# A two-layer hybrid decoder step on one core: the attention contexts of sample b - 1 move from behind page pair 3 to behind page pair 5 of sample b

## The chip, the core and the metric

The kernel runs on one core of a Trainium2 chip. The metric is the device time of one execution in microseconds (us), as a median over executions. The engines are TensorE (PE, with its weight loads listed as PEld), VectorE (DVE), ScalarE (ACT), GpSimd (POOL) and SyncE (SP), which here only issues DMAs.

## What is computed

One inference step of a decoder with two layers, for a prompt of 256 tokens and for 8 samples of one new token each. In every layer four head groups work side by side: a state space scan, a matrix memory, latent attention over a paged cache, and cross attention into 256 memory tokens. The change touches the two attentions of the 8 samples. A sample's cache is 16 pages of 128 positions, each position a latent of 256 numbers and a rotary key of 64:

```python
past_lat = cache_mla_latent[l, page_table].reshape(bs, past_len, KV_RANK)
past_kr = cache_mla_krope[l, page_table].reshape(bs, past_len, MLA_ROPE)
...
k_nope = rms_norm(jnp.einsum('bkr,rhd->bkhd', all_lat, lp['w_uk']), lp['kn_nope_g'])
...
s = (jnp.einsum('bqhd,bkhd->bhqk', qn, k_nope)
     + jnp.einsum('bqhr,bkr->bhqk', qr, k_rope)).astype(jnp.float32) * scale
...
p = jax.nn.softmax(s, axis=-1).astype(lat.dtype)
ctx = jnp.einsum('bhqk,bkc->bqhc', p, lat)
```

So for each sample the keys of all 2048 positions are formed from the latents (for their norms), the scores are taken, a softmax runs over all of them, and the probabilities weight the same latents: that last product is the context.

## The kernel before, in words

Every engine runs a program written out by hand, and the engines meet only at semaphores; the order of work on an engine is the order of its code. A layer first projects prompt and samples together and works off the prompt; then comes the stage that the change touches, in which the 8 samples go through one after another (line 794 on: sample 0, a loop over samples 1 to 6, sample 7).

**PE in a sample** goes through 8 page pairs g = 0 to 7 (`sample`, L531). Page pair g means `turn(g + 1)`, four transposes of the next pair's latents into one PSUM bank (L497), and `keys(g)`, 16 matmuls that form the keys of two pages (L510) and one for their rotary scores (L514). At g = 7 the turn is that of the *next* sample's first pair, and ahead of it PE waits at L541 until all pages of the next sample have landed. A turn also waits until ACT has copied the turn before it out of the bank, and the keys of page j wait until ACT has squared page j - 2. Somewhere in sample b stands the `context` (L517 on) of sample b - 1: it waits for the softmax sums (`p_sum`), and then runs the sums (L523), 16 products of probabilities with latents (L525) and 8 for the memory values (L528). At its end it signals `cx_mm`.

**ACT in a sample** copies the turn (L886), copies raw scores (L893) and squares the keys (L896) of each page. Behind the squares of page 3 stand the exponentials of the softmax of sample b - 1 (L905 to L907), so the copy of turn 3 stands behind them.

**DVE in a sample** sums the squares of each page (`key_sum`, L1113), and between these sums, at fixed pages j, it does everything else:

```python
if j == 7:
    context_out(l, before, 1 - u)
...
if j == 6:
    dve.wait_ge(*rows_in(l, 16 * b + 16))
    mem_scores(l, b, u)
if j == 8:
    dve.wait_ge(*decayed(l, b + 1))
    update(l, b, u, 0)
if j == 10:
    update(l, b, u, 1).then_inc(rows_used.sem, 1)
if j == 11 and not more:
    gated()
```

`context_out` (L1182 to L1187) waits for `cx_mm`. ACT can square page j only when page j - 2 has been summed. `gated` (last sample only) prepares what the layer's last norms need (L1043, L431).

**The latents** lie in two buffers, lat0 for even samples and lat1 for odd ones. The context of sample b - 2, which PE runs during sample b - 1, is the last reader of the buffer into which the latents of sample b go. SP's loop for sample b therefore waits for it:

```python
sp.wait_ge(*cx_mm(l, b - 1))
load_values(l, b - 1)
load_latents(u, places)
```

Counts of `cx_mm` start at two, so this waits for the context of sample b - 2. `load_values` is one DMA of 512 KB (L276) and `load_latents` 16 DMAs of 128 KB (L273). Behind them in SP's queue stand the states of sample b (L280, L281), its memory keys (L287, free once `mem_scores` of b - 1 is done), its rows (L290, free once `update` of b - 1 is done), then 16 register loads of page numbers and the 16 rotary DMAs (L269) of sample b + 1.

Of the kernel before, what the change touches and what calls it, by code (L numbers as in the profile page):

```python
# [103 lines left out]
def build(nc, d):  # L104
    ctx = ExitStack()
    with ctx:
# [302 lines left out]
        def _(pe):  # L409
# [82 lines left out]
            def turn(l, b, u, g):  # L492

                pe.wait_ge(*t_sb(l, 8 * b + g))
                for q in range(2):
                    for c in range(2):
                        last = nc.tensor.transpose(ps[:, 0, (2 * q + c) * P:(2 * q + c + 1) * P],  # L497
                                                   latb[u][:, 2 * g + q, c * P:(c + 1) * P], ident)
                last.then_inc(t_mm.sem, 1)

            def keys(l, b, u, g):

                pe.wait_ge(*t_sb(l, 8 * b + (g + 1)))
                for q in range(2):
                    j = 2 * g + q
                    pe.wait_ge(*k_sq(l, PAGES * b + (j - 1)))
                    at = 2 * u
                    for half in range(2):
                        for c in range(2):
                            last = mm(ps[:, 1 + 2 * (j % 2) + half, 0:258], latT[:, g % 2, q, c, :],  # L510
                                      wk[:, 2 * c + half, at:at + 258], start=c == 0, stop=c == 1)
                    last.then_inc(k_mm.sem, 1)

                mm(ps[:, 5 + u, 8 * g:8 * g + 8], kr[:, u, g, :],  # L514
                   qrs[:, bass.ds(b, 1), :].rearrange("p o h -> p (o h)"), start=True, stop=True).then_inc(pair_mm.sem, 1)

            def context(l, b, u):  # L517

                pe.wait_ge(*p_sum(l, b + 1))
                pe.wait_ge(*cx_out(l, b - 1))  # L520
                pe.wait_ge(*mv_in(l, 16 * b + 16))
                at = 32 * u
                mm(ps[:, 7, at:at + 8], ones, sm[:, u, 16:24], start=True, stop=True)  # L523
                for j in range(PAGES):
                    mm(ps[0:4, 7, 128:384], prob[:, u, j, :], latb[u][:, j, :], start=j == 0, stop=j == PAGES - 1)  # L525
                for h in range(HEADS):
                    for m in range(2):
                        last = mm(ps[:, 7, at + 16 + h:at + 17 + h], memv[:, m, h * P:(h + 1) * P],  # L528
                                  probx[:, u, m, h:h + 1], start=m == 0, stop=m == 1)
                last.then_inc(cx_mm.sem, 1)  # L530

            def sample(l, b, u, before, pages_next):

                if before is not None:
                    pe.wait_ge(*mx_in(l, b - 1))
                pe.wait_ge(*q_in(l, b + 1))
                for g in range(8):
                    if g < 7:
                        turn(l, b, u, g + 1)
                    elif pages_next is not None:  # L540
                        pe.wait_ge(*lat_in[1 - u](l, pages_next))  # L541
                        turn(l, b + 1, 1 - u, 0)
                    keys(l, b, u, g)
                    if g == 2 and before is not None:
                        context(l, before, 1 - u)

            pe.sem_inc(o_mm.sem, 2)
# [14 lines left out]
            with pe.Fori(0, DEPTH) as l:  # L562
# [228 lines left out]
                pe.wait_ge(*lat_in[0](l, 512))  # L791
                turn(l, 0, 0, 0)
                sample(l, 0, 0, None, 512)
                with pe.Fori(0, NB // 2 - 1) as i:
                    for u in (1, 0):
                        b = 2 * i + (1 if u else 2)
                        sample(l, b, u, b - 1, 512 * i + 1024)
                sample(l, NB - 1, 1, NB - 2, None)
                sums(l, 9, 0, [[(P, nsq_ssd[:, 2 * i + j, :]) for j in range(2)] for i in range(2)])
                sums(l, 10, 2, heads(1))  # L800
# [900 lines left out]
```

## Time and profile before

| what | value |
|---|---|
| device time, three executions | 1595.89, 1598.56, 1601.15 us; median 1598.56 us |
| span of the profiled execution, first to last instruction | 1593.9 us |
| PE busy in the span | 1481.5 us (93%) |
| PEld, DVE, ACT, POOL busy | 1172.2, 600.2, 429.2, 83.6 us |
| mean DMA rate over the span | 116 GB/s |
| mean granted clock of TensorE | 0.947 of full speed |

The profiled execution is known by its span alone; its own time is not listed apart, and the median of the three executions lies 4.7 us above the span. The sample stages are the stretches from about 370 to 736 us and from about 1156 to 1521 us. In the views of the trace all times are us from the start of the span; durations of one instruction in an instruction's own row are us too.

### The profile page before, as it was taken

How to read it: one execution, taken by the hardware profiler on the slowest of the kernel's cores; microseconds unless marked ns; L12 is line 12 of the kernel's file. 1: busy time of each engine (PE TensorE's matmuls, PEld its weight loads, DVE VectorE, ACT ScalarE, POOL GpSimd, SP SyncE). 2: the span in 40 equal slices, each digit the busy share in tenths (PEclk: the TensorE clock that was granted, in tenths of full speed). 3: DMA queues.
4: the chain of work that ended last, by engine and by line, in shares of the span. 5: the costliest groups of instructions: out<-in, count | busy, mean ns of one | idle time of the engine just before them, and what ended most of it. 6: DMA issues, size and time to landing. Idle time of an engine off the chain costs nothing. (4 is left out here: it accounts for less than half of the span.)

```text
span 1593.9 us, 23020 instructions
## 1 busy us (share of the span) xinstructions
PE 1481.5 (93%) x7040; PEld 1172.2 (74%) x7040; DVE 600.2 (38%) x1318; ACT 429.2 (27%) x1035; POOL 83.6 (5%) x144
## 2 busy tenths in 40 slices
PE   6999998779999999989979999888798999999897
PEld 5888864648688788876868886655586887788686
DVE  3000255545345555442120005364364444444611
ACT  0000534313333333320000006332142333333300
POOL 0000000000000000000000000000000000000000
PEclk9999999969999999997989999898799999999989
DMA  6644420104243444401364434201053434343022
GB/s 257 211 151 152 142 87 29 55 14 146 84 128 131 148 136 149 138 28 43 142 239 154 157 133 147 75 3 60 9 185 107 144 114 144 114 148 115 16 80 106
DMA packets 92485, 184.15 MB, mean 116 GB/s; under 512 B 15051, under 2 KB 66004, under 8 KB 80598
## 3 DMA queue, kind: packets, MB, share of 16 engines
q1 hardware_dynamic: 76838, 98.94, 19.0%
q0 software_dynamic: 10944, 75.76, 13.6%
q10 hardware_dynamic: 4608, 8.39, 1.4%
q8 instruction: 34, 0.56, 0.2%
q14 instruction: 61, 0.50, 0.1%
HBM read 169.15 MB, written 13.90 MB: 115 GB/s over the span
## 5 line engine op out<-in xcount | busy, mean ns | idle before, releaser
L510 PE MATMUL ps<-wk,scr 128*128 128x258 f32 x2048 | 470.4, 383 | 0.0
L510 PEld LDWEIGHTS ps<-wk,scr 128*128 128x128 f32 x2048 | 381.5, 191 | 50.5
L422 PE MATMUL ps<-uT,ring 128*128 128x264 f32 x1376 | 311.3, 390 | 13.8 <-DVE uT L1255 11.5
L422 PEld LDWEIGHTS ps<-uT,ring 128*128 128x128 f32 x1376 | 263.6, 192 | 61.5 <-issue 16.0
L1113 DVE TENSOR_REDUCE ssq<-scr 128x4 f32<-128x512 f32 x256 | 170.1, 681 | 223.2 <-ACT scr L896 220.9
L896 ACT ACTIVATE scr<-ps 128x512 f32<-128x512 f32 x256 | 151.4, 594 | 2.9 <-DVE ssq L1113 2.9
L525 PE MATMUL ps<-lat,prob 128*4 128x256 f32 x512 | 121.6, 399 | 0.0
L828 PE MATMUL ps<-pt,ring 128*128 128x264 f32 x512 | 120.7, 397 | 0.0
L1269 DVE COPY pt<-ps 128x264 f32 x40 | 17.3, 432 | 267.2 <-PE ps L422 267.2
L828 PEld LDWEIGHTS ps<-pt,ring 128*128 128x128 f32 x512 | 100.4, 197 | 17.9
L886 ACT ACTIVATE scr<-ps 128x512 f32<-128x512 f32 x128 | 76.2, 595 | 136.4 <-PE ps L497 136.4
L893 ACT ACTIVATE raws<-ps 128x4 f32<-128x4 f32 x256 | 44.2, 173 | 234.1 <-PE ps L510 234.1
L525 PEld LDWEIGHTS ps<-lat,prob 128*4 128x4 f32 x512 | 44.9, 90 | 69.0 <-issue 12.1
L943 ACT ACTIVATE pt<-ps 128x264 f32 x40 | 15.6, 390 | 279.9 <-PE ps L422 279.9
L497 PE MATMUL ps<-cst,lat 128*128 128x128 f32 x512 | 81.3, 281 | 4.2 <-ACT lat L1032 2.8
L369 POOL DMA_DIRECT2D ring<-in_weights x76 | 40.7, 535 | 712.6 <-PE ps L422 321.8
L497 PEld LDWEIGHTS ps<-cst,lat 128*128 128x128 f32 x512 | 64.1, 161 | 4.9 <-issue 3.0
L856 ACT ACTIVATE scr<-ps,cst 128x528 f32<-128x528 f32 (+5 forms) x23 | 17.4, 756 | 182.9 <-PEq L847 78.8
L514 PEld LDWEIGHTS ps<-qrs,kr 128*128 128x128 f32 x256 | 48.6, 190 | 7.0
L1528 DVE TENSOR_TENSOR xT<-ps,xT 128x264 f32 x16 | 6.9, 433 | 108.7 <-PE ps L828 108.7
L514 PE MATMUL ps<-qrs,kr 128*128 (+1 forms) x256 | 36.4, 214 | 0.0
L1166 DVE TENSOR_TENSOR sm<-sm,scur 128x4 f32<-128x4 f32 x16 | 2.6, 163 | 87.6 <-POOL sm L402 87.6
(291 smaller groups left out, 1395.9 us busy)
## 6 DMA issues: line engine op xcount, KB each, us to landing
ring<-in_weights POOLq DMA_DIRECT2D x68, 1024.0 KB, 5.0
lat<-in_lat SPq DMA_DIRECT2D x256, 128.0 KB, 2.9
rows<-rowscr SPq DMA_DIRECT2D x16, 1024.0 KB, 4.8
kr<-in_krope SPq DMA_DIRECT2D x256, 32.0 KB, 2.0
uT<-in_memv SPq DMA_DIRECT2D x16, 512.0 KB, 3.5
uT<-in_memk SPq DMA_DIRECT2D x16, 512.0 KB, 5.2
states<-in_ssm SPq DMA_DIRECT2D x16, 256.0 KB, 3.4
states<-in_mlC SPq DMA_DIRECT2D x16, 256.0 KB, 4.9
```

The source lines that it names most:

```text
L369: pool.dma_start(ring[:, u, 0:wide], weights[:, 0:wide]).then_inc(slot_in[u].sem, 16)
L422: last = mm(ps[:, bank, 0:T], w[:, k, :], u3[:, k, :], start=k == 0, stop=k == KT - 1)
L497: last = nc.tensor.transpose(ps[:, 0, (2 * q + c) * P:(2 * q + c + 1) * P], latb[u][:, 2 * g + q, c * P:(c + 1) * P], ident)
L510: last = mm(ps[:, 1 + 2 * (j % 2) + half, 0:258], latT[:, g % 2, q, c, :], wk[:, 2 * c + half, at:at + 258], start=c == 0, stop=c == 1)
L514: mm(ps[:, 5 + u, 8 * g:8 * g + 8], kr[:, u, g, :], qrs[:, bass.ds(b, 1), :].rearrange("p o h -> p (o h)"), start=True, stop=True).then_in ...
L525: mm(ps[0:4, 7, 128:384], prob[:, u, j, :], latb[u][:, j, :], start=j == 0, stop=j == PAGES - 1)
L828: last = mm(ps[:, c, 0:T], w[:, k, :], pt[:, Z + k, :], start=i == 0, stop=i == MIX_TILES - 1)
L856: fn(out, mean, ACT.Ln, bias=eps[0:out.shape[0]], scale=scale)
L886: fn(latT[:, g % 2], ps[:, 0, :], ACT.Copy).then_inc(t_sb.sem, 1)
L893: fn(raws[:, u, j, :].rearrange("p (a h) -> p a h", a=2), ps[:, first_bank:first_bank + 2, scores_at:scores_at + 2], ACT.Copy)
L896: fn(sqd[:, j % 2, :].rearrange("p (a n) -> p a n", a=2), ps[:, first_bank:first_bank + 2, keys_at:keys_at + 256], ACT.Square).then_inc(k_ ...
L1113: red(ssq[:, u, j, :], sqd[:, j % 2, :].rearrange("p (h n) -> p h n", h=4), AXX, ALU.add).then_inc(k_red.sem, 1)
```

## The change

In `sample` on PE, the context of the sample before follows page pair g = 4 where it followed g = 2. Nothing else is edited.

```diff
                     keys(l, b, u, g)
-                    if g == 2 and before is not None:
+                    if g == 4 and before is not None:
                         context(l, before, 1 - u)
```

The rows of PE's program show it (lat, scr, wk, qrs, kr, prob, sm, probx, uT are buffers in SBUF, ps is PSUM; an ISA row is a wait). In the first sample that has a context (sample 1), PE's program before, behind the third page pair:

```order
L514 MATMUL ps<-qrs,kr 128x8
L519 REGISTER_ALU
L521 ISA
L523 MATMUL ps<-sm,cst 128x8
L525 MATMUL ps<-lat,prob 4x256 x16
L528 MATMUL ps<-probx,uT 128x1 x8
L494 ISA
L497 MATMUL ps<-cst,lat 128x128 x4
L506 ISA
L510 MATMUL ps<-wk,scr 128x258 x4
```

Now the turn of the fifth pair (L497) follows there at once, with no wait for the softmax ahead of it:

```order
L514 MATMUL ps<-qrs,kr 128x8
L494 ISA
L497 MATMUL ps<-cst,lat 128x128 x4
L506 ISA
L510 MATMUL ps<-wk,scr 128x258 x4
```

The other end is PE's wait for the next sample's pages (L541). In the changed program the context is followed by page pairs 6 and 7 and then by that wait; the second of the two pairs, which repeats the first row by row, is left out here:

```order
L528 MATMUL ps<-probx,uT 128x1 x8
L494 ISA
L497 MATMUL ps<-cst,lat 128x128 x4
L506 ISA
L510 MATMUL ps<-wk,scr 128x258 x4
L506 ISA
L510 MATMUL ps<-wk,scr 128x258 x4
L514 MATMUL ps<-qrs,kr 128x8
...
L541 ISA
L494 ISA
```

Before, four page pairs stood between L528 and L541; now two do. The programs of DVE, ACT, POOL and SP are the same instruction for instruction.

## Rows read from the trace of the kernel before

**Rows 1.** The page's first part: busy time, share of the span, instructions.

```profile
PE 1481.5 (93%) x7040; PEld 1172.2 (74%) x7040; DVE 600.2 (38%) x1318; ACT 429.2 (27%) x1035; POOL 83.6 (5%) x144
```

**Rows 2.** Windows: length, then busy (instructions) per engine, clock, DMA share, GB/s.

```profile
453.60:495.65 42.05, 42.01 (x229) 34.08 (x228) 20.47 (x44) 15.69 (x45) 2.63 (x4) 1.00 0.43 139
...
422.30:431.40 9.10, 9.08 (x35) 3.43 (x35) 1.17 (x2) 0.41 (x1) 2.03 (x2) 0.81 0.08 22
```

**Rows 3.** Timeline of PE, samples 2 to 7: start, length, line, out<-in, count.

```profile
453.60 0.63 PE L497 MATMUL ps<-cst,lat 128*128 128x128 f32 x4
...
466.06 0.39 PE L523 MATMUL ps<-sm,cst 128*128 128x8 f32 x2
466.38 7.07 PE L525 MATMUL ps<-lat,prob 128*4 128x256 f32 x32
...
475.19 0.63 PE L497 MATMUL ps<-cst,lat 128*128 128x128 f32 x4
...
491.56 0.63 PE L497 MATMUL ps<-cst,lat 128*128 128x128 f32 x4
...
664.47 0.63 PE L497 MATMUL ps<-cst,lat 128*128 128x128 f32 x4
```

**Rows 4.** Timeline of SP's queue, same samples: DMA issues.

```profile
475.35 0.34 SPq L276 DMA_DIRECT2D uT<-in_memv  x1
475.89 8.43 SPq L273 DMA_DIRECT2D lat<-in_lat  x16
...
491.19 0.33 SPq L290 DMA_DIRECT2D rows<-rowscr  x1
508.97 10.34 SPq L269 DMA_DIRECT2D kr<-in_krope  x16
```

**Rows 5.** DMA view at 484.0:484.35, 441.7:442.1 and 1398.8:1399.2: a load's last DMA.

```profile
lat<-in_lat SPq DMA_DIRECT2D x1, 128.0 KB, 3.3
...
lat<-in_lat SPq DMA_DIRECT2D x1, 128.0 KB, 4.5
...
lat<-in_lat SPq DMA_DIRECT2D x1, 128.0 KB, 2.7
```

**Rows 6.** Timeline around the contexts that wait, PE and ACT; [idle <-releaser].

```profile
421.03 0.57 ACT L886 ACTIVATE scr<-ps 128x512 f32<-128x512 f32 x1
...
422.32 0.38 PE L523 MATMUL ps<-sm,cst 128*128 128x8 f32 x2 [3.76 <-DVE sm L1175]
422.63 8.76 PE L525 MATMUL ps<-lat,prob 128*4 128x256 f32 x32
...
1208.02 0.38 PE L523 MATMUL ps<-sm,cst 128*128 128x8 f32 x2 [4.38 <-DVE sm L1175]
```

**Rows 7.** DMA view of 475:489: GB/s in 40 slices of 0.35 us.

```profile
GB/s 0 0 0 82 94 211 269 304 416 372 325 299 322 322 284 325 231 138 269 287 304 187 170 249 304 281 293 217 263 278 293 275 243 310 249 217 211 217 339 322
```

**Rows 8.** Timeline of sample 7's end: PE, DVE.

```profile
684.04 1.95 PE L528 MATMUL ps<-probx,uT 128*128 128x1 f32 x16
...
692.58 0.16 DVE L1182 COPY owns<-sm 128x4 f32<-128x4 f32 x1
...
697.00 1.27 DVE L1113 TENSOR_REDUCE ssq<-scr 128x4 f32<-128x512 f32 x2
...
701.28 0.68 DVE L1113 TENSOR_REDUCE ssq<-scr 128x4 f32<-128x512 f32 x1
...
705.07 2.62 DVE L1113 TENSOR_REDUCE ssq<-scr 128x4 f32<-128x512 f32 x4
...
707.99 2.05 PE L431 MATMUL ps<-lat,cst 128*128 128x264 f32 x8 [1.92 <-ACT lat L1043]
717.91 0.59 PE L523 MATMUL ps<-sm,cst 128*128 128x8 f32 x2 [2.88 <-DVE sm L1175]
718.43 9.74 PE L525 MATMUL ps<-lat,prob 128*4 128x256 f32 x32
```

**Rows 9.** Window from `context_out` to the last key sum of sample 7.

```profile
692.58:707.69 15.11, 13.49 (x71) 11.90 (x69) 14.17 (x29) 6.93 (x18) 0.00 (x0) 1.00 0.03 10
```

## The prediction, made before the changed kernel was run

> **What bounds the kernel now.** I read the page's busy shares first, then the windows of the sample stage, then PE's timeline inside one sample, then SP's queue in the same stretch. PE is busy 1481.5 us of 1593.9 [rows 1]; no other compute engine comes near. Inside a sample it is the bound without a gap: 42.01 busy of 42.05 us at full granted clock in sample 2, while DVE has 20.47 us of work and ACT 15.69 [rows 2]. So in this stage any time for which PE waits goes to the end of the kernel, and work that PE does in another order costs nothing by itself.
>
> PE's timeline gives the lengths [rows 3]. From the turn behind the context (475.19) to the next sample's first turn (491.56) lie four page pairs, 16.37 us, so a pair takes 4.09 us. The context takes 475.19 - 466.06 = 9.13 us. Eight pairs and a context are 41.87 us; samples 2 to 6 took (664.47 - 453.60) / 5 = 42.17 us each, so 0.30 us of small waits are left per sample.
>
> Then the load. The value load is issued at 475.35, 0.16 us behind the end of the context, the latents follow at 475.89, and the queue needs 8.43 us for the 16 of them, to 484.3 [rows 4]. The last of them lands 3.3 us after its issue, at about 484.05 + 3.3 = 487.3 [rows 5]. PE wants the pages at 491.56 [rows 3]: the margin is 4.2 us. This is the number on which all hangs. The end of the context starts this load, because the context is the last reader of the buffer.
>
> **The change, part by part.** *Work moved.* In 14 samples (1 to 7 of both layers) the same instructions stand two page pairs later. No instruction is added or removed, so the moved work costs nothing itself.
>
> *The load loses two page pairs of cover.* Up to the context's end nothing in SP's queue hurries it, so issue and landing keep their distance to that end: 487.3 - 475.19 = 12.1 us. PE now has only two pairs between, 2 x 4.09 = 8.2 us. It waits 12.1 - 8.2 = 3.9 us at L541. That happens wherever a following sample has pages: at the end of samples 1 to 6, twelve times in all. Bounds: the latents' last landing was between 2.7 and 4.5 us in other loads [rows 5] against 3.3, so the wait lies between 3.3 and 5.1 us. Could SP be late for another reason? Ahead of the value load it has the rows, the page numbers and the rotary keys of the same round. It issues rows at 491.19 and ends the rotary keys at 519.3, 28 us later [rows 4]. In the changed kernel the rows can go about 11 us after a context (the latents' issue ends 9.0 us after it, states and memory keys are three more issues of about 0.34 us [rows 4], and `update` is through 8.7 us after `context_out` begins: 692.58 to 701.28 [rows 8]), so the rotary keys are out some 39 us after a context, and the next context ends some 47 us after the last. That part stays hidden, with some 8 us to spare.
>
> *The clock behind each wait.* After the one wait of this size in the stage, 3.76 us, the 16 products of the context took 8.76 us where they take 7.07 [rows 3, 6], and the window shows a mean clock of 0.81 there against 1.00 [rows 2]: 1.69 us lost at the lower of the two levels (1.2 of 2.4 GHz). I take 1.7 us behind each of the twelve waits. Below, it could be nothing (a wait of 1.92 us in the tail leaves eight matmuls of 264 columns at 2.05 us, 0.26 each [rows 8], against 7.07 / 32 = 0.22 for 256 columns [rows 3]); above, a wait of 2.88 us there is followed by 9.74 us for the same products, 2.7 us more [rows 8]. 3.9 us is nearest to 3.76, so 1.7. Together 12 x (3.9 + 1.7) = 67.2 us.
>
> *The wait that goes.* The softmax now has 8.2 us more before the context. The 0.30 us in samples 2 to 6 go: 10 x 0.30 = 3.0 us. In sample 1 PE waited 3.76 us [rows 6], but not all of this goes. ACT copies turn 3 behind the exponentials, at 421.03 for 0.57 us, and the next turn needs that copy. PE, free at 422.32 - 3.76 = 418.56, now waits there until 421.6, 3.0 us instead of 3.76, and I leave the clock loss behind it. That is 0.7 us in each layer, 1.4 in all.
>
> *DVE is held longer.* It stops at `context_out`, page 7, until the context ends. By then PE and ACT have pages 8 and 9 ready. From `context_out` to the last key sum of sample 7 DVE is busy 14.17 of 15.11 us [rows 9], nearly back to back, so behind the later context it needs these 15.1 us again. In samples 1 to 6 this hides behind the load: PE's keys of page 13 need the square of page 11, that needs the sum of page 9, which ends 697.65 - 692.58 = 5.1 us after `context_out` starts [rows 8], and PE gets there a pair and a half, 6.1 us, after the context; what it meets later in the sample comes behind the wait of 3.9 us. Without that cover DVE's 15.1 us would be what PE meets, as in sample 7. There no load is waited for, and the tail shows it. The old context ended at 684.04 + 1.95 = 685.99 and the last sum at 705.07 + 2.62 = 707.69, 21.7 us later [rows 8]. The new context ends 8.2 us later and the sum 15.15 us after that: the tail starts 1.65 us later in each layer, 3.3 in all. What PE loses ahead of the norms' sums (L431, 707.99) it would lose anyway in the wait of 2.88 us at 717.91, which hangs on the same chain.
>
> *The sum.* 67.2 - 3.0 - 1.4 + 3.3 = 66.1 us. The span goes from 1593.9 to 1660; against the median of 1598.56, 4.7 above that span, **1665 us**.
>
> **A rule weighed against the rows.** The 2.62 MB of one load (values and 16 pages) take from 475.35 to 487.3, 11.95 us, in the rows: 219 GB/s [rows 4, 5]. The Trainium skill, "DMA: Bandwidth & Descriptors", section "Anatomy of one DMA — SWDGE (gpsimd) path", fits a DMA of GpSimd's path as 2.0 us plus its bytes over 436 GB/s, which as an estimate would be 8.0 us for 2.62 MB as one transfer. By this the pages would just be there when PE asks, and the twelve waits would be nothing. The trace does not agree: its load is of 17 DMAs from SP's queue and takes 11.95 us.
>
> **Rivals.** (a) *The load hides after all.* For it: slices of the load move up to 416 GB/s [rows 7], nearly twice its mean, and nothing else asks much of the DMA then. Against it: the issue alone takes 8.43 us [rows 4], and that is SP's pace, not the DMA's. It decides at 8.2 us from context to last landing. Then 3.3 - 3.0 - 1.4 = -1.1 us are left, 1597.5: no change.
>
> (b) *Faster: the softmax wait is the only thing that counts.* One mechanism, at the place where the context stood: ACT gets its copy out early enough that sample 1 loses nothing, its clock stays up, and each new wait for pages is as short as in (a). From a load under 8.2 us on, it gives 2 x (3.76 + 1.69) + 3.0 - 3.3 = 10.6 us, 1588. Against it stand the 12.1 us of the rows and ACT's order, in which the copy is behind the exponentials.
>
> (c) *The waits are there, but the clock holds.* 12 x 3.9 - 1.1 = 45.7 us: 1644. For it: the wait of 1.92 us left no mark. Against it: the one of 3.76 us did.
>
> (d) *Both dearer.* Landings of 4.5 us and 2.7 us of clock: 12 x (5.1 + 2.7) - 1.1 = 92.5 us: 1691.
>
> **How the numbers follow.** The forecast, with its own range of 1654 to 1677, gets 0.70; (c) 0.13; (d) and what lies toward it 0.11; (a) 0.04; (b) 0.02. The range of 1643 to 1682 takes in (c) and the lower part of (d). About 0.3% is what a measurement of this kernel can tell from no change: faster than that 0.02 (b), within it 0.04 (a), slower 0.94.
>
> **What would show it.** In the changed trace, PE should sit idle about 3.9 us ahead of the turn that stands ahead of the last keys in samples 1 to 6, with no engine but a DMA behind it, and the 16 matmuls behind it should take about 1.7 us longer than they do elsewhere. Samples 2 to 6 should take about 47.5 us each. SP's value load should still follow the context by 0.2 us and the last latent by about 12. In sample 1 a wait of about 3 us should stand ahead of the turn behind page pair 2, with ACT's copy as releaser. From the end of sample 7's context to the norms' sums (L431) it should be about 15.5 us, where it was 707.99 - 685.99 = 22.0. The prediction is wrong if the pages land within 8.2 us of the context, if the wait does not lower the clock, or if DVE's backlog reaches PE ahead of the load.

## The result, and the profile after

The changed kernel takes 1667.02 us (median of four runs, 1664.75 to 1671.25) where the kernel before took 1597.67: a ratio of 1.0436, with a 95% interval of 1.0417 to 1.0455. The forecast was 1665 in a range of 1643 to 1682. The profiled execution took 1667.7 us, 1.7 above its span of 1666.0; span against span the loss is 72.1 us.

The page's first part, as [rows 1]: PE has 28 us more busy time for the same 7040 matmuls.

```profile
PE 1509.3 (91%) x7040; PEld 1190.6 (71%) x7040; DVE 603.4 (36%) x1318; ACT 430.8 (26%) x1035; POOL 85.9 (5%) x144
```

PE's waits in the changed kernel (who waited, for whom, us in total, times, longest). The first line was not there before. The wait for the softmax sums, 15.4 us in nine times before, is down to two in the tails; in its place PE waits for ACT's copy (L886), which was 1.4 us before.

```profile
PE ps L497 <- DMA lat<-in_lat: 47.8, 12, 4.8
...
PE ps L497 <- ACT scr L886: 8.3, 4, 3.7
PE ps L431 <- ACT lat L1043: 6.5, 2, 3.2
...
PE ps L523 <- DVE sm L1175: 1.9, 2, 1.1
```

Timeline of PE in sample 2 and two later places, as [rows 3]: the two page pairs behind the context begin at 489.37 and 493.47, then PE stands for 4.54 us until the last latent has landed, and the 16 matmuls of the next page pair take 5.33 us.

```profile
480.56 7.07 PE L525 MATMUL ps<-lat,prob 128*4 128x256 f32 x32
...
489.37 0.63 PE L497 MATMUL ps<-cst,lat 128*128 128x128 f32 x4
493.47 0.63 PE L497 MATMUL ps<-cst,lat 128*128 128x128 f32 x4
502.37 0.65 PE L497 MATMUL ps<-cst,lat 128*128 128x128 f32 x4 [4.54 <-DMA lat<-in_lat]
502.85 5.33 PE L510 MATMUL ps<-wk,scr 128*128 128x258 f32 x16
...
508.16 0.63 PE L497 MATMUL ps<-cst,lat 128*128 128x128 f32 x4
...
597.05 0.65 PE L497 MATMUL ps<-cst,lat 128*128 128x128 f32 x4 [3.69 <-DMA lat<-in_lat]
597.54 3.65 PE L510 MATMUL ps<-wk,scr 128*128 128x258 f32 x16
```

Windows, columns as in [rows 2]: sample 3 is 47.18 us long with the same work in it that took 42.30 us before; behind the wait at 452.8 the mean granted clock is 0.58, behind the one at 597.05, the only one of the twelve after which the matmuls keep their pace, it is 1.00.

```profile
508.16:555.34 47.18, 43.82 (x229) 35.18 (x228) 20.62 (x44) 15.76 (x45) 2.63 (x4) 0.96 0.38 123
452.80:459.80 7.00, 6.97 (x22) 5.82 (x23) 0.69 (x1) 1.26 (x3) 0.00 (x0) 0.58 0.76 258
597.05:601.16 4.11, 4.11 (x23) 3.67 (x23) 0.69 (x1) 1.26 (x3) 0.00 (x0) 1.00 0.95 345
```

SP's queue in the same sample, as [rows 4]: the value load still goes 0.17 us behind the start of the turn that follows the context (489.37), the 16 latents take 8.89 us to issue, and the rows now follow at 500.65, 11.3 us after that start.

```profile
489.54 0.34 SPq L276 DMA_DIRECT2D uT<-in_memv  x1
490.08 8.89 SPq L273 DMA_DIRECT2D lat<-in_lat  x16
...
500.65 0.33 SPq L290 DMA_DIRECT2D rows<-rowscr  x1
```

The load's last DMA (DMA view at 498.6:498.95), as [rows 5], lands 3.6 us after its issue: about 498.65 + 3.6 = 502.25, where PE goes on.

```profile
lat<-in_lat SPq DMA_DIRECT2D x1, 128.0 KB, 3.6
```

The tail of layer one, as [rows 8]: from the end of the last moved context (724.30 + 1.95 = 726.25) to the norms' sums 15.5 us.

```profile
724.30 1.95 PE L528 MATMUL ps<-probx,uT 128*128 128x1 f32 x16
...
741.72 3.66 PE L431 MATMUL ps<-lat,cst 128*128 128x264 f32 x8 [3.23 <-ACT lat L1043]
...
751.53 0.39 PE L523 MATMUL ps<-sm,cst 128*128 128x8 f32 x2 [1.08 <-DVE sm L1175]
751.85 8.76 PE L525 MATMUL ps<-lat,prob 128*4 128x256 f32 x32
```

### The profile page after: what moved, and what is told of

Its sections match the earlier page's. It is cut to its first block and busy times, and to the rows that moved or that the text cites. A ratio compares the mean times of both kernels' runs of the same rounds, so it can differ in the third digit from the quotient of the medians.

```text
span 1666.0 us, 23020 instructions
## 1 busy us (share of the span) xinstructions
PE 1509.3 (91%) x7040; PEld 1190.6 (71%) x7040; DVE 603.4 (36%) x1318; ACT 430.8 (26%) x1035; POOL 85.9 (5%) x144
## 5 line engine op out<-in xcount | busy, mean ns | idle before, releaser
L510 PE MATMUL ps<-wk,scr 128*128 128x258 f32 x2048 | 493.2, 396 | 0.2
L510 PEld LDWEIGHTS ps<-wk,scr 128*128 128x128 f32 x2048 | 395.1, 199 | 60.6 <-ACT scr L896 4.0
L422 PE MATMUL ps<-uT,ring 128*128 128x264 f32 x1376 | 311.2, 390 | 14.6 <-DVE uT L1255 11.5
L497 PE MATMUL ps<-cst,lat 128*128 128x128 f32 x512 | 84.3, 289 | 58.9 <-DMA lat<-in_lat 47.8
L886 ACT ACTIVATE scr<-ps 128x512 f32<-128x512 f32 x128 | 76.2, 596 | 162.0 <-PE ps L497 162.0
L525 PE MATMUL ps<-lat,prob 128*4 128x256 f32 x512 | 116.9, 388 | 0.0
L497 PEld LDWEIGHTS ps<-cst,lat 128*128 128x128 f32 x512 | 64.5, 162 | 60.9 <-issue 51.9
L1182 DVE COPY owns<-sm 128x4 f32 (+1 forms) x16 | 2.7, 170 | 159.2 <-PE ps L528 159.2
```

Of the source, the lines that this page charges most:

```text
L422: last = mm(ps[:, bank, 0:T], w[:, k, :], u3[:, k, :], start=k == 0, stop=k == KT - 1)
L886: fn(latT[:, g % 2], ps[:, 0, :], ACT.Copy).then_inc(t_sb.sem, 1)
```

## The experiments

The theory: the context's end starts the load of the next sample's latents, the load takes about 12 us from there, every page pair behind the context hides 4.09 us of it, and what is not hidden is a wait of PE with a loss of clock behind it. The rivals: DVE, held at the context, is what PE waits for; the length of the load is a matter of bytes and not of SP's issues; the slow matmuls behind the wait have another cause than PE's idleness. All edits are against the changed kernel, and ratios are against the kernel before, run on the same chip. The changed kernel itself has only the four times above, so a difference from its 1667.02 us can hold a difference between chips, and where it matters the ratios are compared too.

**One pair later instead of two (pair3), and the same with the latents issued first (pair3_latents_first).**

```diff
-                    if g == 4 and before is not None:
+                    if g == 3 and before is not None:
```

```diff
+                        load_latents(u, places)
                         load_values(l, b - 1)
-                        load_latents(u, places)
```

> The contexts follow page pair 4 (g = 3), one pair later than before instead of two. Theory (the load of the next sample's latents starts at the end of the context and needs 12.1 us, of which each page pair behind the context hides 4.09): three pairs hide 12.3 us, so the twelve waits for pages fall from about 4 us to 0 to 0.5 us; the small softmax waits go as in the changed kernel, and DVE's last sum is not later than before. 1591 to 1597 us, the same as before or a little faster. Rival (DVE, held at the context, is what PE waits for): half of the change's loss stays, about 1632 us.

> As pair3, and SP issues the 16 latent loads ahead of the value load. Theory: the last latent is issued 0.53 us earlier, so what is left of the waits goes: 0 to 4 us below pair3, 1590 to 1595 us. Rival (the value load's bytes hold the latents back): the latents land about 2 us earlier, which shows only as a wider margin here.

pair3: 1593.98 us, ratio 0.9979 (0.9964 to 0.9995). pair3_latents_first: 1592.36 us, ratio 0.9972 (0.9953 to 0.9992). In pair3, 0.3 us of waiting for pages is left in the whole kernel, and the 15.4 us for the softmax sums are gone but for the tails (5.5), with 8.5 for ACT's copy instead:

```profile
PE ps L497 <- ACT scr L886: 8.5, 4, 3.8
PE ps L523 <- DVE sm L1175: 5.5, 2, 2.8
...
PE ps L497 <- DMA lat<-in_lat: 0.3, 1, 0.3
```

So the whole loss lies in the second of the two pairs, as 3 x 4.09 = 12.3 against 12.1 us says. Both kernels come out faster than before by two to three tenths of a per cent; the interval excludes no change, but by little, and which of the two is the faster can't be told.

**One pair later still (pair6).** The edit is `g == 5` for `g == 4`.

> The contexts follow page pair 6 (g = 5), one pair later than in the changed kernel. Theory (pages): one pair of cover less, so each of the twelve waits grows by 4.09 us to about 8.1 us, the clock behind it loses no more than it does, and the tail, which hangs on DVE's 15.1 us behind the context, moves by a pair in each layer: 1667 + 49 + 8 = 1724 us. Rival (the loss is a clock or order effect that does not grow with the place): 1667 to 1685 us.

1717.13 us, ratio 1.0753 (1.0733 to 1.0773), 7 us under the theory's number and far over the rival's. But the waits did not grow as the theory says: PE now meets DVE's backlog ahead of the load. The timeline of PE behind one of the contexts (it ends at 546.91), with ACT's squares between:

```profile
549.39 6.63 PE L510 MATMUL ps<-wk,scr 128*128 128x258 f32 x16 [2.00 <-ACT scr L896]
...
552.43 0.60 ACT L896 ACTIVATE scr<-ps 128x512 f32<-128x512 f32 x1 [3.03 <-DVE ssq L1113]
...
558.40 1.11 PE L497 MATMUL ps<-cst,lat 128*128 128x128 f32 x4 [2.26 <-DMA lat<-in_lat]
```

PE waits for ACT's squares (29.3 us in all), which wait for DVE's sums, and only 35.2 us of waiting are put down to the pages. But the turn still starts 558.40 - 546.91 = 11.5 us after the context: the load ends last, and DVE's backlog uses part of the time for which PE would have waited anyway. Both waits together are 64.5 us, only 17 more than the 47.8 of the changed kernel. The keys' group accounts for the rest, 525.3 us here against 493.2:

```profile
L510 PE MATMUL ps<-wk,scr 128*128 128x258 f32 x2048 | 525.3, 413 | 29.5 <-ACT scr L896 29.3
```

So the end of the load was forecast rightly, and with it the time; that each wait would be 8.1 us, and that the clock would lose no more than before, was not: between this context and the turn (546.90 to 558.40) the mean granted clock is 0.70, and slower matmuls fill some of the time that was forecast as waiting.

**DVE not held (pair5_out_late).** DVE takes up the context behind page 11's sum.

```diff
-                        if j == 7:
+                        if j == 11:
                             context_out(l, before, 1 - u)
```

> The changed kernel with DVE's step for the context taken up behind the sum of page 11 instead of page 7, so that DVE is not held while PE works on the context. Theory (pages): the twelve waits for pages stay at about 4 us each, only the tail of 1.65 us per layer goes: about 1664 us. Rival (DVE held at the context is what costs): most of the loss goes, 1600 to 1615 us.

1662.38 us, ratio 1.0417 (1.0390 to 1.0443). The waits for pages stay as they were, 47.1 us in twelve, and the norms' wait in the tails (L431) falls from 6.5 to 4.5:

```profile
PE ps L497 <- DMA lat<-in_lat: 47.1, 12, 4.4
...
PE ps L523 <- DVE sm L1175: 4.6, 2, 2.8
PE ps L431 <- ACT lat L1043: 4.5, 2, 2.3
```

DVE's idle time at `context_out` (L1182) falls from 159.2 us in all, 11 per sample, to 11.4: that is not what PE pays for. The 4.6 us against the changed kernel look like the forecast's 3.3 for the tails, but do not come from there. From sample 7's first turn to L817 the two layers take 68.49 + 68.62 = 137.1 us here and 137.2 in the changed kernel: the waits at L431 are 2.0 us shorter, those at L523 2.7 us longer. The intervals of the two ratios overlap, so that this kernel is faster than the changed one is not shown.

**Half of the pages (pair5_8_latents).** Samples 2 to 7 load 8 of 16 pages of latents.

```diff
-            def load_latents(u, places):
-                for j, page in enumerate(places):
+            def load_latents(u, places, part=False):
+                for j, page in enumerate(places[0:8] if part else places):
                     sp.dma_start(latb[u][:, j, :], one("lat", page)).then_inc(lat_in[u].sem, 16)
+                if part:
+                    sp.sem_inc(lat_in[u].sem, 128)
...
-                        load_latents(u, places)
+                        load_latents(u, places, True)
```

> The changed kernel, in which samples 2 to 7 load only 8 of their 16 pages of latents (the other 8 pages are left as an earlier sample left them, so outputs of these samples are not the reference's). All work on PE, ACT and DVE stays. Theory (pages): eight issues less take 4.2 us out of a load of 12, the pages are there in time, and the waits and clock losses go: 1667 - 12 x 5.6 = 1600 us, or up to 1610 where DVE's backlog is uncovered at page 15. Rival (DVE or the order of PE's work costs): stays at 1650 to 1667 us.

1602.70 us, ratio 1.0036 (1.0017 to 1.0056). With PE's, ACT's and DVE's work in the changed place but a shorter load, the loss is gone but for some 6 us; the waits for pages are 0.5 us in one place. So the place of the context on PE costs no more than these 6 us by itself. This run takes away half of the issues and half of the bytes together; the next one divides them.

**Half of the bytes (pair5_half_bytes).** The same 16 issues per sample, each with the first 128 of 256 numbers of a position.

```diff
-            def load_latents(u, places):
+            def load_latents(u, places, part=False):
+                n = 128 if part else 256
                 for j, page in enumerate(places):
-                    sp.dma_start(latb[u][:, j, :], one("lat", page)).then_inc(lat_in[u].sem, 16)
+                    sp.dma_start(latb[u][:, j, 0:n], one("lat", page)[:, 0:n]).then_inc(lat_in[u].sem, 16)
...
-                        load_latents(u, places)
+                        load_latents(u, places, True)
```

> The changed kernel, in which samples 2 to 7 load only the first 128 of the 256 numbers of every latent (the rest is left as an earlier sample left it, so outputs of these samples are not the reference's): the same 16 issues, half the bytes. If SP's pace of issue sets the load's length: 16 issues still take 8.4 us or more, only the last landing is a little shorter, waits of 3.2 to 3.8 us remain: 1657 to 1665 us. If the bytes set it: 1.57 instead of 2.62 MB, a load of about 7.5 us, no waits: 1600 to 1610 us.

1633.84 us, ratio 1.0222 (1.0199 to 1.0245): between the two, so neither was right as it stood. The rows tell how it divides. SP's queue:

```profile
486.59 0.34 SPq L277 DMA_DIRECT2D uT<-in_memv  x1
487.13 9.38 SPq L274 DMA_DIRECT2D lat<-in_lat  x16
```

The DMA view of that load's last DMA, and PE's waits:

```profile
lat<-in_lat SPq DMA_DIRECT2D x1, 64.0 KB, 1.8
```

```profile
PE ps L498 <- DMA lat<-in_lat: 29.2, 12, 3.3
```

The issue does not get shorter (9.38 us here, 8.05 and 8.75 in neighbouring samples): SP's pace does not hang on the bytes. What is shorter is the last landing, 1.8 to 2.0 us in three loads against 3.0 and 3.6 in two of the changed kernel, and the mean wait, 29.2 / 12 = 2.4 against 4.0 us. Of the 33 us that come back 18.6 are waiting; and behind eight of the twelve shorter waits the keys' 16 matmuls take 3.65 us, where in the changed kernel they do so behind one, which at 1.7 us each is another 12. (One added line moves the line numbers by one here: L498 is L497 of the other kernels.)

**The latents ahead of the values (pair5_latents_first).** The second diff of pair3_latents_first alone.

> The changed kernel (context behind the fifth page pair) with the 16 latent loads issued ahead of the value load. Theory (SP's pace of issue sets the load's length): one issue less ahead of the last latent, 0.53 us, so the twelve waits shrink from 4.0 to about 3.5 us: 1667 - 12 x 0.53 = 1661 us. Rival (the bytes set it): 0.52 of 2.62 MB less ahead of the last latent, about 2.3 us, waits of about 1.7 us and perhaps a clock that holds: 1620 to 1640 us.

1650.09 us, ratio 1.0335 (1.0310 to 1.0360), 17 us back where 6 were expected and 27 to 47 for the rival. The waits fall to 37.7 us, by 0.84 each and not 0.53. The issue saved explains 0.53; where the other 0.3 come from is not shown (in three of these loads the last latent landed 2.1, 3.3 and 4.2 us after its issue). The other 7 us are clock again: five of the twelve waits, of 2.5 to 3.3 us, are followed by 3.65 us for the 16 matmuls.

```profile
641.91 0.65 PE L497 MATMUL ps<-cst,lat 128*128 128x128 f32 x4 [2.52 <-DMA lat<-in_lat]
642.40 3.65 PE L510 MATMUL ps<-wk,scr 128*128 128x258 f32 x16
```

**PE kept busy in the wait (pair5_filled, pair5_filled_16, pair5_filled_wide).** Ahead of each wait for pages PE multiplies ones by ones: nine times 128 x 64 in the first, 16 times in the second, eight times 128 x 256 in the third, which also waits ahead of them until DVE has read out the context.

```diff
                     elif pages_next is not None:
+                        if before is not None:
+                            for i in range(9):
+                                mm(ps[:, 7, 64:128], ones, cst[:, K_ONE:K_ONE + 64], start=True, stop=True)
                         pe.wait_ge(*lat_in[1 - u](l, pages_next))
```

> The changed kernel with nine matmuls of ones by ones (128 x 64, into columns of PSUM that nothing reads) on PE ahead of each of the twelve waits for pages, some 3.4 us of work that falls into the wait. Theory: the wait for pages keeps its end, but PE is not idle ahead of it, the granted clock stays at the upper level, and the 1.6 us lost behind each wait come back: about 1667 - 12 x 1.6 = 1648 us. Rival (the slower matmuls behind the wait are not a matter of the clock, or the clock costs nothing): 1667 us or, where the fill is too long, a little more.

> As pair5_filled, with 16 of the small matmuls (128 x 64) instead of nine, which by that run's 2.20 us for nine fill 3.9 us, so that PE has nearly no idle time left ahead of the turn. Theory (the clock falls because PE stands idle): the page waits end when they did, the clock holds and the matmuls behind are as fast as elsewhere: 1645 to 1652 us. Rival (weight loads and 64 columns do not count as much work for the clock): matmuls behind stay slow, 1660 to 1668 us.

> As pair5_filled, with eight matmuls of 128 x 256, as wide as those of the keys, some 3.5 us of work, ahead of each wait for pages (into columns of PSUM that DVE has read out by then). Theory: the clock holds behind all twelve waits, only the waits themselves, about 4 us each, are left of the loss: 1667 - 12 x 1.6 = 1648 us, with about 0.5 us of idle time ahead of each turn. Rival (the slow matmuls behind the wait come from the pages' arrival and not from idle time): 1662 to 1670 us.

pair5_filled: 1662.73 us, ratio 1.0415 (1.0390 to 1.0440), the rival's number. But its fill was too short. The timeline of PE: nine matmuls (18 instructions) took 2.20 us, and 1.98 us of idleness stayed.

```profile
448.21 2.20 PE L543 MATMUL ps<-cst 128*128 128x64 f32 x18
452.38 0.89 PE L497 MATMUL ps<-cst,lat 128*128 128x128 f32 x4 [1.98 <-DMA lat<-in_lat]
453.06 5.14 PE L510 MATMUL ps<-wk,scr 128*128 128x258 f32 x16
```

pair5_filled_16: 1646.00 us, ratio 1.0321 (1.0277 to 1.0365). pair5_filled_wide: 1646.81 us, ratio 1.0302 (1.0254 to 1.0349). The timeline of pair5_filled_16 at the same place:

```profile
448.94 3.76 PE L543 MATMUL ps<-cst 128*128 128x64 f32 x32
452.73 0.65 PE L497 MATMUL ps<-cst,lat 128*128 128x128 f32 x4
453.22 3.65 PE L510 MATMUL ps<-wk,scr 128*128 128x258 f32 x16
```

The turn starts when it did, but the matmuls behind it keep their pace, and 21 us come back (18 by the ratios) although nothing useful was added. Behind all twelve fills of this kernel, and of pair5_filled_wide, the keys' 16 matmuls take 3.65 us; what is left of idleness ahead of the turns is at most 0.5 us here and 1.15 us there. The keys' group over the whole kernel (busy us, mean ns) shows the same, first the changed kernel, then pair5_filled_16:

```profile
L510 PE MATMUL ps<-wk,scr 128*128 128x258 f32 x2048 | 493.2, 396 | 0.2
```

```profile
L510 PE MATMUL ps<-wk,scr 128*128 128x258 f32 x2048 | 474.7, 386 | 0.2
```

## Why the prediction was right, step by step

**The waits for pages: right.** 12 x 3.9 = 46.8 us were forecast, 47.8 were measured, between 3.36 and 4.81. The experiments show the cause: one pair more of cover removes them (pair3), half of the pages removes them (pair5_8_latents), the same issues with half of the bytes leave 29.2 us of them (pair5_half_bytes), and with DVE not held they stay (pair5_out_late). The load took 502.25 - 489.37 = 12.9 us from the turn behind the context in sample 2 (12.1 forecast). The rule of the Trainium skill ("DMA: Bandwidth & Descriptors", section "Anatomy of one DMA — SWDGE (gpsimd) path"), which is stated for a DMA of GpSimd's path and by which the load was estimated at 8.0 us, does not carry over to this train of 17 DMAs from SP's queue in the changed kernel either.

**The clock behind them: right in sum.** 12 x 1.7 = 20.4 us were forecast. The keys' and turns' groups are longer by 493.2 - 474.7 + 84.3 - 81.6 = 21.2 us in the changed kernel than with the wait filled. It is not the same behind each wait. From the turn behind the wait to the next turn, where a pair takes 4.09 us, one of the twelve takes 4.11 and the other eleven take 5.47 to 7.06: 1.4 to 3.0 us are lost there, 21.4 in all. The 1.7 was near the mean (1.8). The prediction's bounds of nothing and 2.7 us hold for all but two, which lost 2.9 and 3.0.

**The softmax wait: half right.** That ACT's copy would hold PE in sample 1 was right: 3.22 us ahead of the turn (422.85) in layer one and 3.7 us in layer two, 3.0 forecast. That the clock loss would stay behind it was right in one layer of two: in layer one the next turn follows after 4.27 us, where a pair takes 4.09, in layer two after 5.96.

```profile
422.85 0.66 PE L497 MATMUL ps<-cst,lat 128*128 128x128 f32 x4 [3.22 <-ACT scr L886]
...
427.12 0.63 PE L497 MATMUL ps<-cst,lat 128*128 128x128 f32 x4
...
1242.65 0.66 PE L497 MATMUL ps<-cst,lat 128*128 128x128 f32 x4 [3.67 <-ACT scr L886]
...
1248.61 0.64 PE L497 MATMUL ps<-cst,lat 128*128 128x128 f32 x4
```

The 3.0 us of small waits in samples 2 to 6 were misread. The kernel before waits there five times, 1.6 us in all; the rest of the 0.30 per sample was PE's busy time, as [rows 2] had it (42.01 busy of 42.05 us in sample 2). The five waits went, the rest stayed: sample 3 is 47.18 us long, which is 41.87 for the bare work, 3.36 of waiting, 1.69 of clock and 0.26 that is no wait.

**DVE held longer: right, and with it the tail's start.** 15.5 us from the last context to the norms' sums were forecast and measured. The cost of it was mis-sized. From sample 7's first turn to the end of the tail's context chain (L817) layer one took 764.70 - 696.54 = 68.16 us where it took 68.21 before: the 1.65 us came back. They did arise: the last context's sums (L523) start 54.99 us after that first turn, 53.44 before, so 1.55 us later, though PE's wait ahead of them is 1.08 us instead of 2.88. What came back lies behind them, with a mean granted clock of 0.87 instead of 0.73 from L523 to L817: 13.17 us instead of 14.77, of which the products give 0.98 (8.76 us instead of 9.74 [rows 8]). The prediction's sum leaves the stretch behind L523 as long as before. In layer two 0.8 us came back in the same way, and from the first turn to L817 it is 1.1 us longer.

**The sum.** In the two sample stages the loss is 31.0 and 37.3 us, 68.3 in all, against 66.1 forecast. The waits for pages with their clock are 47.8 + 21.4 = 69.2 of it (67.2 forecast), the tails 1.0 (3.3 forecast), so all that was gained is 1.9 (4.4 forecast). That the two small terms, each over twice too large, cancel to within 0.2 us is luck; that they are small against the first is not. The other 3.9 us of the 72.1 between the two profiled spans lie outside these stages, where neither kernel differs; what they come from is not shown. By medians the loss is 69.4 us. The span was forecast at 1660 and came out at 1666.0; that 1665 lies nearer to 1667.02 has to do with the 4.7 us by which the forecast was set above the span, where the changed kernel's median lies 1.0 above its own. None of the rivals happened, but rivals (a) and (c) can be seen in experiments: a load that hides leaves about no change (pair3, pair5_8_latents), and waits without a loss of clock give 1646 us (pair5_filled_16), where (c) had 1644.

## What to carry to other kernels

Before an instruction is moved later, look up what its *end* releases, not only what its start waits for: here it was the last reader of a buffer, and the refill had 4.2 us to spare, so one page pair of 4.09 us was free and the second cost all of it. The spare time between landing and use is the budget for such a move, and it is read from two rows. A wait on TensorE can cost more than its length: here eleven of twelve waits of 3.4 to 4.8 us took 1.4 to 3.0 us more in the matmuls behind them, so shortening a wait a little can bring back more than what was cut.

## What the runs showed of the hardware that was not expected

- The clock behind a wait is not decided by the wait's length alone. The 16 matmuls were slow behind waits of 2.18 and 2.25 us in pair5_half_bytes, and at full pace behind 3.26 us in pair5_latents_first and 3.69 us in the changed kernel. An idle stretch of 1.98 us behind 2.20 us of small matmuls was followed by slow matmuls too. What decides it is not shown by these runs.
- What PE did in the wait mattered, not what for: with 16 matmuls of 128 x 64 ahead of the turn, or eight of 128 x 256, whose results nobody reads, the 16 matmuls behind it took 3.65 us in all 24 places, and the kernels took 1646.0 and 1646.8 us.
- SP's issue of a latent page took 0.50 to 0.59 us whether the page had 128 or 64 KB (16 of them took 8.05 to 9.17 us in the twelve loads of the changed kernel and 8.05 to 9.38 in those of pair5_half_bytes); as far as the landings were read, the bytes showed in the last landing alone, 1.8 to 2.0 us with 64 KB against 2.1 to 4.5 with 128.
